# Two-block decoder layer stack: constants loaded and waited for up front, norms applied before the transposes, one loop body on VectorE

**Profile.** One profiled execution on the slowest core, in us unless ns is written; L12 is line 12 of the kernel. 1 busy time (PEld: TensorE's weight loads), 2 busy tenths in 40 slices (PEclk: granted clock), 3 DMA queues, 4 the chain that ended last, 5 costly groups with the idle time before them and its releaser, 6 DMA issues.

```text
span 1555.0 us, 21257 instructions
## 1 busy us (share of the span) xinstructions
PE 1476.0 (95%) x8256; PEld 1080.6 (69%) x8256; DVE 676.4 (43%) x1064; ACT 545.3 (35%) x816; POOL 444.6 (29%) x160
## 2 busy tenths in 40 slices
PE   7999999999999999999889989998999999999997
PEld 6888899988888999987667669964544444454442
DVE  4774475555763656544508525644211211212111
ACT  5656543345656533335345421112111111111111
POOL 4362443434452443437978111100000000000000
PEclk9989999999989999999989979999999999999999
DMA  7341456554331455547673600027599999999995
GB/s 259 123 154 57 135 172 209 166 208 141 138 136 55 165 188 193 187 162 233 213 226 87 225 19 41 1 109 324 235 428 427 429 427 428 424 421 422 427 427 230
DMA packets 44423, 351.89 MB, mean 226 GB/s; under 512 B 5187, under 2 KB 7151, under 8 KB 19759
## 3 DMA queue, kind: packets, MB, share of 16 engines
q1 hardware_dynamic: 43358, 348.73, 58.6%
q10 hardware_dynamic: 864, 1.76, 0.3%
q0 software_dynamic: 112, 0.17, 0.1%
HBM read 347.71 MB, written 1.07 MB: 224 GB/s over the span
## 4 chain that ended last, share of the span: by engine, by line
PE 50%; issue 21%; POOL 11%; DMA 11%; DVE 3%; ACT 2%; POOLq 1%; DVEq 0%; SPq 0%; ACTq 0%
PE psum L1651 11%; DMA ring<-in_w_expert_up 10%; POOL weights_split L878 9%; PE psum L1029 7%; PE psum L1030 7%; PE psum L1031 7%; PE psum L1678 4%; PE psum L1019 3%; PE psum L1610 2%; PE psum L1619 1%; PE psum L1483 1%; DMA weights_raw<-in_second_w 1%; PE psum L1395 1%; DMA arena<-arena 1%; PE psum L1413 1%
## 5 line engine op out<-in xcount | busy, mean ns | idle before, releaser
L878 POOL TENSOR_TENSOR weights_split<-weights_raw,weights_split 128x2048 fp32r<-128x2048 f32 (+4 forms) x108 | 389.2, 3619 | 412.6 <-ACT weights_split L1752 412.4
L1752 ACT ACTIVATE weights_split<-weights_raw 128x2048 fp32r<-128x2048 f32 (+4 forms) x154 | 243.6, 1585 | 285.2 <-PE psum L1031 277.3
L1651 PE MATMUL psum<-ring,arena 128*64 128x512 f32 x976 | 225.8, 597 | 14.2 <-DMA ring<-in_w_expert_up 13.1
L1651 PEld LDWEIGHTS psum<-ring,arena 128*64 128x64 f32 x976 | 73.6, 138 | 149.1 <-issue 149.1
L1029 PE MATMUL psum<-weights_split,h_split 128*128 128x512 f32 (+3 forms) x400 | 152.6, 381 | 12.8 <-DVE arena L2435 6.4
L1029 PE MATMUL psum<-weights_split,hidden_split 128*128 128x512 f32 (+1 forms) x384 | 152.2, 396 | 3.3 <-ACT arena L1777 3.3
L1031 PE MATMUL psum<-weights_split,h_split 128*128 128x512 f32 (+3 forms) x400 | 150.8, 377 | 0.0
L1030 PE MATMUL psum<-weights_split,h_split 128*128 128x512 f32 (+3 forms) x400 | 150.7, 377 | 0.0
L1030 PE MATMUL psum<-weights_split,hidden_split 128*128 128x512 f32 (+1 forms) x384 | 150.2, 391 | 0.0
L1031 PE MATMUL psum<-weights_split,hidden_split 128*128 128x512 f32 (+1 forms) x384 | 149.7, 390 | 0.0
L1029 PE MATMUL psum<-h_split,weights_split 128*128 128x256 f32 x512 | 145.2, 284 | 1.4 <-DVE weights_split L878 1.4
(11 more groups left out here) (371 smaller groups left out, 2161.1 us busy)
## 6 DMA issues: line engine op xcount, KB each, us to landing
weights_raw<-in_layer_w SPq DMA_DIRECT2D x94, 1024.0 KB, 4.8
arena<-in_w_expert_down SPq DMA_DIRECT2D x32, 2048.0 KB, 13.4
ring<-in_w_expert_up SPq DMA_DIRECT2D x32, 2048.0 KB, 17.1
ring<-in_w_expert_gate SPq DMA_DIRECT2D x29, 2048.0 KB, 16.3
weights_raw<-in_second_w SPq DMA_DIRECT2D x44, 512.0 KB, 4.6
arena<-in_w_expert_gate SPq DMA_DIRECT2D x3, 2048.0 KB, 9.2
weights_raw<-in_layer_w SPq DMA_DIRECT2D x6, 768.0 KB, 4.1
ring<-in_w_out SPq DMA_DIRECT2D x2, 2048.0 KB, 17.0
```

What stands on the lines that cost most here:

```text
L878: eng.tensor_tensor(W.part(j, 1, n), W.raw(j, n), W.part(j, 0, n).bitcast(F32), ALU.subtract).then_inc(W.lo[W.pieces[j][1]], 1)
L1651: ins = pe.matmul(bank[half(j), :], xe[h][:, k, half(j)], w[j][:, k, :], start=(k == 0), stop=(k == KD - 1))
L1752: act.activation(W.part(j, 0, w), W.raw(j, w), ACT.Copy).then_inc(W.hi, 1)
```

**Timings so far.**

| | before |
|---|---|
| median of 3 runs | 1557.17 us (1556.83 to 1560.67) |
| the profiled execution's own time | 1556.83 us |
| its span in the profile | 1555.0 us |
| TensorE busy | 1476.0 us (95%) |
| VectorE / ScalarE / GpSimd busy | 676.4 / 545.3 / 444.6 us |
| mean granted TensorE clock | 0.977 of full speed |

**Task.**

```python
for l in range(DEPTH):                       # DEPTH = 2
    h = rmsnorm(x, g_mix[l])
    (cq, ckv, kr, aq, ak, av, qi, ki, wi, rq, rk, rv, rg) = split(h @ w_in[l])
    q = rmsnorm(cq, g_q[l]) @ w_uq[l]        # 256x768 @ 768x768
    kv = rmsnorm(ckv, g_kv[l]) @ w_ukv[l]    # 256x256 @ 256x1024
    o_a = mla_attention(q, kv, kr)           # 8 heads, causal, scale 96 ** -0.5
    o_b = dsa_attention(aq, ak, av, top 64 keys of the index scores of qi, ki, wi)
    o_c = silu(rg) * head_groupnorm(retention(rq, rk, rv))
    x = x + concat(o_a, o_b, o_c) @ w_out[l]
    x = x + square(relu(rmsnorm(x, g_mlp[l]) @ w_ff1[l])) @ w_ff2[l]
x = rmsnorm(x, g_final)
```

**Change tried.** The constants `first_c` and the second gain table are now loaded from the sync queue ahead of the first weights, the gains of the layer from ScalarE's queue after its first two copies; TensorE, ScalarE, VectorE and GpSimd all wait once for both constant tables before anything else, and TensorE does 12 matmuls on constants in place of 5. VectorE writes the normed latent rows (`scale_rows`, four instructions) to `xn`, TensorE transposes those, and ScalarE's emptyings of q and kv lose their per-row factor. In the attention part `project_q(1)`, `project_q(2)` and the product for kv each come later than one pair of attention steps, with the order of the banks and of the other engines to match; near the layer's end the first half of `project_out(1, 1)` moves behind `turn_probs` and `attend_values` of its step. VectorE's two layers become a hardware loop. In the second block ScalarE does two of its weight copies after a sum of squares and not before it.

```diff
--- before.py
+++ after.py
@@ -326,8 +326,8 @@
     plan += interleave("retT", T, (4, 5), "A")
     plan += interleave("retS", len(RET_UNITS), (6, 7, 4, 5), "V")
     plan += [scores[0], scores[1]] + interleave("retO", T, (6, 7), "V")
-    plan += [turned[0], turned[1]] + interleave("uq", 2 * T, (0, 1, 2, 3), "A") + [scores[2], scores[3]]
-    plan += [values[0], values[1]] + interleave("ukv", 2 * T, (0, 1, 2, 3), "A") + [turned[2], turned[3]]
+    plan += [turned[0], turned[1], scores[2], scores[3]] + interleave("uq", 2 * T, (0, 1, 2, 3), "A")
+    plan += [values[0], values[1], turned[2], turned[3]] + interleave("ukv", 2 * T, (0, 1, 2, 3), "A")
     plan += [values[2], values[3]] + [("mlaT", j, (6, 7, 4, 5)[j], "V") for j in range(4)]
     plan += [("mlaT", 4 + j, j, "A") for j in range(4)] + mix[2:]
     for g in range(N_DSA, NG + 2):
@@ -751,7 +751,7 @@
         bias_dram = nc.dram_tensor("bias_by_distance", (ATT_H, 384), F32).ap()
 
 
-        shared_loaded, consts_loaded = sem("shared_loaded"), sem("consts_loaded")
+        consts_loaded = sem("consts_loaded")
         x_loaded = sem("x_loaded")
         consts_set = sem("consts_set")
         rounded_set = sem("rounded_set")
@@ -765,7 +765,7 @@
         hT_hi = sig("hT_hi", 16)
         hid_hi = sig("hid_hi", 2 * FFB)
         std_ready = sig("std_ready", 3)
-        rstd_q_ready = sig("rstd_q_ready", 1)
+        xn_ready = sig("xn_ready", T)
         idx_roped = sig("idx_roped", 1)
         kr_roped = sig("kr_roped", 1)
         q_roped = sig("q_roped", 1)
@@ -891,7 +891,9 @@
         @block.sync
         def _(sp):
             sp.dma_start(x, io["x"][0].rearrange("(t p) d -> p t d", p=P)).then_inc(x_loaded, 16)
-            sp.dma_start(shared_c[:], io["shared_c"]).then_inc(shared_loaded, 16)
+            sp.dma_start(shared_c[:], io["shared_c"]).then_inc(consts_loaded, 16)
+            sp.dma_start(gains2[:, 0:3 * KD], io["gains2"]).then_inc(gains2_loaded, 16)
+            sp.dma_start(phase_c[:, 0:first_w], io["first_c"]).then_inc(consts_loaded, 16)
             with sp.Fori(0, DEPTH) as l:
                 for j, (name, _, _) in enumerate(LW.pieces):
                     LW.wait_raw_free(sp, j, l)
@@ -1022,6 +1024,7 @@
 
         @block.tensor
         def _(pe):
+            pe.wait_ge(consts_loaded, 32)
             def split_products(W, units, h, weight, turn):
 
                 def product(out, a, b, first, last):
@@ -1057,10 +1060,10 @@
                     read(name, ins)
                 return product, arrived, read, part
 
+            pe.wait_ge(rounded_set, 1)
             pe.sem_inc(LU.full, LU.n)
             pe.sem_inc(LW.used, len(LW.used_order))
-            pe.wait_ge(rounded_set, 1)
-            for _ in range(5):
+            for _ in range(12):
                 pe.matmul(psum[:, 0, 0:SEQ], ident, causal, start=True, stop=True)
             with pe.Fori(0, DEPTH) as l:
                 units = UnitView(LU, pe, psum, l)
@@ -1176,8 +1179,8 @@
                 project_in(4, 0)
                 project_in(4, 1)
                 project_in(5, 0)
-                units.wait_emptied(*(("proj", T * b + t) for b in (2, 3) for t in range(T)))
-                transposes(pe, units, "tr2", proj[:, :, C_CQ:C_RQ])
+                xn_ready.wait(pe, T, l)
+                transposes(pe, units, "tr2", xn)
                 project_in(5, 1)
 
                 ret_roped.wait(pe, 1, l)
@@ -1196,11 +1199,11 @@
                         ins = pe.matmul(bank[:, j * P:(j + 1) * P], retT[r, 2 + h // 2, s * P:(s + 1) * P],
                                         retT[r, h // 2, t * P:(t + 1) * P], start=True, stop=True)
                     units.finish(("retS", i), ins)
-                project_q(1)
                 units.wait_emptied(*(("dsaT", t) for t in range(T)))
                 mask_ready.wait(pe, 1, l)
                 attend_scores(0)
                 attend_scores(1)
+                project_q(1)
                 units.wait_emptied(*(("retS", i) for i in range(len(RET_UNITS))))
                 units.wait_emptied(("proj", 5 * T), ("proj", 5 * T + 1))
                 for t in range(T):
@@ -1215,15 +1218,15 @@
                     units.finish(("retO", t), ins)
                 turn_probs(0)
                 turn_probs(1)
-                project_q(2)
                 mask_ready.wait(pe, 2, l)
                 attend_scores(2)
                 attend_scores(3)
+                project_q(2)
                 attend_values(0)
                 attend_values(1)
-                part("ukv", ("ukv", 0, 0), [(T * c, slice(c * 512, (c + 1) * 512)) for c in range(2)], Q_RANK // P, True, True, hTq)
                 turn_probs(2)
                 turn_probs(3)
+                part("ukv", ("ukv", 0, 0), [(T * c, slice(c * 512, (c + 1) * 512)) for c in range(2)], Q_RANK // P, True, True, hTq)
                 attend_values(2)
                 attend_values(3)
 
@@ -1256,8 +1259,6 @@
                         units.wait_emptied(("mixT", 2), ("mixT", 3))
                     if 1 <= n <= 4:
                         project_out(0, 1, (n - 1) // 2, (2 * ((n - 1) % 2), 2 * ((n - 1) % 2) + 1), n == 4)
-                    if g == NG:
-                        project_out(1, 1, 0, range(4))
                     if 1 <= n <= NG - N_DSA:
                         turn_probs(g - 1)
                     if n >= 2:
@@ -1265,8 +1266,8 @@
                     if g == NG + 1:
                         units.wait_emptied(*(("O", N_DSA + u) for u in (0, 2, 3)))
                         turn_mix(0)
-                    if g == NG + 1:
-                        project_out(1, 1, 1, range(4), True)
+                    if g >= NG:
+                        project_out(1, 1, g - NG, range(4), g == NG + 1)
                 units.wait_emptied(*(("O", g) for g in range(NG)))
                 turn_mix(1)
                 units.wait_emptied(("mixT", 0))
@@ -1756,14 +1757,12 @@
 
         @block.scalar
         def _(act):
-            act.dma_start(gains[:], io["gains"][0]).then_inc(gains_loaded, 16)
-            act.dma_start(gains2[:, 0:3 * KD], io["gains2"]).then_inc(gains2_loaded, 16)
+            act.wait_ge(x_loaded, 16)
             act.wait_ge(consts_set, 1)
-            act.wait_ge(shared_loaded, 16)
+            act.wait_ge(consts_loaded, 32)
             act.activation(eye_r[:], ident, ACT.Copy)
             act.activation(causal_r[:], causal, ACT.Copy).then_inc(rounded_set, 1)
-            act.wait_ge(x_loaded, 16)
-            act.dma_start(phase_c[:, 0:first_w], io["first_c"]).then_inc(consts_loaded, 16)
+            act.dma_start(gains[:], io["gains"][0]).then_inc(gains_loaded, 16)
             with act.Fori(0, DEPTH) as l:
                 units = UnitView(LU, act, psum, l)
 
@@ -1862,24 +1861,23 @@
                 split_after("uq", 0, 1)
                 empty_turned(0)
                 empty_turned(1)
-                rstd_q_ready.wait(act, 1, l)
+                exponentials(2)
+                exponentials(3)
+                ret_var_ready.wait(act, 1, l)
+                act.activation(ret_rstd, ret_var, ACT.Sqrt, bias=eps_c, scale=1.0 / RET_E).then_inc(ret_std_ready.sem, 1)
                 w = MLA_H * QK // 2
                 for c in range(2):
                     for t in range(T):
                         bank = units.wait_full(("uq", T * c + t))
                         units.emptied_by(("uq", T * c + t), act.activation(
-                            q[:, t, :, :].rearrange("p h e -> p (h e)")[:, c * w:(c + 1) * w], bank[:, 0:w], ACT.Copy, scale=rstd[:, t:t + 1]), "A")
-                exponentials(2)
-                exponentials(3)
-                ret_var_ready.wait(act, 1, l)
-                act.activation(ret_rstd, ret_var, ACT.Sqrt, bias=eps_c, scale=1.0 / RET_E).then_inc(ret_std_ready.sem, 1)
+                            q[:, t, :, :].rearrange("p h e -> p (h e)")[:, c * w:(c + 1) * w], bank[:, 0:w], ACT.Copy, scale=QK ** -0.5), "A")
+                empty_turned(2)
+                empty_turned(3)
                 split_after("uq", 0, 2)
                 for c in range(2):
                     for t in range(T):
                         copy_out(("ukv", T * c + t),
-                                 kv[:, t, 4 * c:4 * c + 4, :].rearrange("p h e -> p (h e)"), 512, scale=rstd[:, T + t:T + t + 1])
-                empty_turned(2)
-                empty_turned(3)
+                                 kv[:, t, 4 * c:4 * c + 4, :].rearrange("p h e -> p (h e)"), 512)
                 split_after("ukv", 0, 0)
                 for j in range(4):
                     bank = units.wait_full(("mlaT", 4 + j))
@@ -1939,9 +1937,10 @@
                 emptyings()
                 split_high(PW.index[stage, b, 3] + SPLITS2)
 
-            split_high(PW.index["rw", 0, 3] + SPLITS2)
+            split_high(PW.index["rw", 0, 1] + SPLITS2)
             act.wait_ge(x_normed, 1)
             sums_of_squares(act, x_rows(entry_squares), std2_ready)
```

(29 more changed lines are left out.)

**Forecast.** The prediction took TensorE, busy 95% of the span, to bound the kernel. It summed 1557.2 + 6.2 + 2 x 1.7 - 2 x 1.5 = 1563.8, less about 0.8, to 1563.0 us, range 1556 to 1569.

**Outcome.** The kernel now needs 1.1% more time.

| | before | after |
|---|---|---|
| median | 1557.41 us (1556.83 to 1560.67) | 1575.86 us (1574.80 to 1578.62) |
| ratio to before | 1 | 1.0108, 95% interval 1.0087 to 1.0130 |
| profiled execution, its span | 1556.83 us, 1555.0 us | 1577.1 us, 1575.3 us |
| TensorE busy | 1476.0 us | 1489.3 us |
| mean granted clock | 0.977 | 0.970 |

The changed kernel is 1.1% slower, by 16.8 us worked out from the ratio. The ratio is taken over more executions than the medians in the table (21 of the changed kernel), so it is not their quotient; the two medians lie 18.4 us apart.

The account below looks back on a forecast made before the run.

Parts of the forecast that it names:

- VectorE's loop: VectorE's two layers turned into a hardware loop; the prediction counted nothing for it.
- The norm ahead of the transposes: Latent-row transposes in each layer wait for VectorE, a 3 us pause partly repaid: about 1.7 us lost per layer.
- The start: First projection moves from 17.20 to about 23.4 through 12 matmuls and waiting for larger constants: 6.2 us lost, once.
- The second block: Earlier sums there were to take about 0.8 us off the total.
- The gain at the end of the attention: The 1.64 us wait ahead of the output projection goes: about 1.5 us gained per layer.
- The counter-case of the prediction: Half-clock stretches amid attention steps (about 4 us per layer) vanish with denser matmuls, giving 1555 us; chance 0.13 faster.

**Why the prediction had the direction right and the size wrong.**

The prediction was 1563.0 us with a range of 1556 to 1569; the kernel took 1575.86 us. Slower was right, by the reasoning that TensorE bounds the kernel and new waits of it are carried to the end. It forecast a loss of 5.8 us, and 16.8 us were measured.

**The main cause of the slowdown is that the change makes TensorE wait longer, at several places, for VectorE and GpSimd; the largest single piece is VectorE's loop.** With VectorE's layers written out again the changed kernel took 1568.21 us, 7.0 us less. With the norm applied late again, by ScalarE at the emptying of the projected banks, it took 4.2 us less, with the second block's weight copies ahead of the sum of squares again 3.1, with the weights' increments first and 5 matmuls 2.9. With all four undone it was 3.0 us above the kernel before (interval -0.3 to 6.2). These four parts are thus 13.8 of the 16.8 us. The loop's part and the sum of the four are clear of the noise by their times. Each of the three smaller ones is not, since its interval overlaps with the changed kernel's; for these the waits in the traces show the mechanism and not the exact price.

**VectorE's loop was counted as nothing; this is the step that failed worst.** The prediction gave no reason for the zero and did not look at the moment in which the loop goes round. At that moment VectorE issued nothing for 2.87 us, right where its first low parts of layer 2 are wanted. The stretch from the transposes of x to the first projection of layer 2 was 3.41 us before, 6.22 after, 3.41 with VectorE written out, and 6.40 in the kernel before with only the loop added, which made that kernel 4.8 us slower (interval 1.1 to 8.6). TensorE, idle for 4.07 us, then ran at a granted clock of 0.58 of full speed in the window from 370 to 374 us; 0.5 is its lower level of 1.2 GHz. That the engine reloads instructions there is likely and not shown: the profile's second instruction queue moved 31 or 32 packets in each of the five kernels with the loop and 27 or 28 in the three without. The Trainium skill ("Advanced Engine Details and Errata", section "Control Flow Timing") has a compare-and-branch at about 108 ns; the 2.87 us measured here are far more than the branch itself. The same page's section "ISA Cache" tells of a cache of 32 KB with two lines of 256 instructions, which fits a refill at the jump back; no run here tests it.

**Whether the loop costs more where transposes wait for VectorE is open.** Layer 2 of the changed kernel took 344.98 us, and 340.43 with VectorE written out, while the loop alone left layer 2 of the kernel before as it was (338.34 against 338.30 us). That looks like a loop and a norm that cost more together. But with the loop and the norm ahead both kept and only the start changed, layer 2 took 341.94 us, and there TensorE waited 1.09 us for the normed rows in place of 4.18. Single executions scatter too much to show it.

**The norm ahead of the transposes: mechanism right, size near.** The prediction read a VectorE instruction of 128x2 elements that lasted 4.17 us, until GpSimd's subtraction ended, as a block, and expected a pause of about 3 us partly paid back by the wait for the rotation, 1.7 us lost per layer. The four instructions took 7.57 us beside GpSimd's work, TensorE waited 2.60 and 4.18 us, and the 5.0 us of waiting for the rotation vanished. With the factor late again 4.2 us came back, against the 3.4 forecast for both layers; the idle time explains 1.5 of it, and the rest isn't shown. At this noise 3.4 and 4.2 can't be told apart. By the Trainium skill ("SBUF — State Buffer", section "Who interferes with whom") VectorE and GpSimd share one pair of ports, and it is an exclusive lock; the trace agrees, with the 3.39 us that a TENSOR_SCALAR of 128x4 took while GpSimd's subtraction ran from 111.59 to 116.09 us, and 0.17 us for the same instruction before it.

**The start: one path seen and priced too high, a second of the same length not seen.** The prediction took 12 matmuls at the price of the first five, 10.3 us, and lost 6.2 us. They took 7.87 us, since the first records after the idle start are the slow ones (10 took 4.28 us before; the 14 more took about 3.6). The measured shift of the first projection was 3.84 us, from 17.20 to 21.04. VectorE's low parts of the activations, which stand behind the matmuls and the transposes, came 3.81 us later, so the path that the prediction followed is real. The prediction did not see another move in the diff: the increments that declare the weight buffers free went behind the waits for the constants, so the first weight load was issued at 8.12 us and not at 2.10, and GpSimd's first low part of a weight was done at 20.98 and not at 17.03. Both paths end within some tenths of a microsecond of each other, before and after, and the first projection waits for the later one. Undoing both, with the increments first and 5 matmuls, brought it to 18.27 us. Neither was undone alone, but in the changed kernel with VectorE written out TensorE began 0.8 us after GpSimd was done, waiting for VectorE, so the earlier weights alone would have given little. The term of 6.2 us was 2.4 us too high, which hid a part of what the sum lacked elsewhere.

**The second block: wrong sign.** The earlier sum of squares was forecast to give 0.8 us, with no row behind the figure. ScalarE waits there for VectorE's norm, and while it waits, GpSimd has no high part to work from: GpSimd was idle 4.88 us, and TensorE waited 3.44 us for it in place of 1.35. GpSimd's subtractions held TensorE in that stretch already before, so ScalarE's copies were the thing not to delay. With them back, that part was 1.8 us shorter.

**The gain at the end of the attention: named rightly, too large.** The wait of 1.64 us per layer became 1.05 us and not nearly nothing; and the same reordering uncovered a new wait of 2.16 us per layer, for a bank that VectorE empties, which `project_q(2)` had covered before. The new order alone, with the other four parts undone, gained nothing that could be measured. The counter-case of the prediction, a denser order that ends the stretches of half clock amid the attention steps, did not come: over 90 us of those steps the granted clock was 0.91 before and 0.94 after in layer 1, and 0.94 before and 0.93 after in layer 2.

**What to carry to other kernels.**

Where one engine bounds a kernel and is idle for only some tens of microseconds, look in a diff for every new thing that this engine can wait for, and for each semaphore increment that has moved behind a wait: an increment that means "this buffer is free" should come before all loads that don't concern it. A hardware loop isn't free on an engine that others wait for right after the jump back; measure the gap there, not the cost per instruction. And an idle gap of TensorE can be paid twice: after 4.07 us of idle time its granted clock was 0.58 in the next window of 4 us, while after 1.27 us of it at the same place in the kernel before the clock stayed at 1.00.

**What the runs showed of the hardware that was not expected.**

- The jump back of VectorE's loop left it without an instruction for 2.87 us, and for 2.98 and 3.05 us in two other kernels that have the loop.
- The scatter between executions of the same kernel goes with TensorE's clock. The kernel before took 1551.33 us at a mean granted clock of 0.984 and 1564.92 us at 0.971; over 23 other executions of it the correlation of time and clock was -0.94. Half a per cent from one execution says nothing.
- TensorE's first matmuls are slow: 10 records took 4.28 us in the kernel before, and 24 took 7.87 us after the change, 5 of them in the first 2 us and 12 in the last 2. The granted clock of the profile reads 1.00 in all of these windows, so at the very start it doesn't show this. After either number the projections ran at full speed.
- A VectorE instruction on 128x4 elements took 0.17 us or 3.39 us, by whether GpSimd was in a long subtraction; it was harmless where TensorE had other work (3.98 us in the kernel before), and TensorE stood idle for 2.16 us where it had not.
